# Linear attention heads: gate pieces and the next head's decay chain placed between a head's tiles, queries and keys in two buffers

**Trace summary.** How to read it: one execution, slowest core, us unless ns; L and a number is a source line. 1 busy time by engine, 2 the same in 40 slices (tenths; PEclk the granted TensorE clock), 3 DMA queues, 4 the chain that set the end, 5 groups by cost and what they waited for, 6 DMA issues and landing times.

```text
span 2741.6 us, 43071 instructions
## 1 busy us (share of the span) xinstructions
PE 2480.1 (90%) x16835; PEld 2187.5 (80%) x16835; DVE 1345.9 (49%) x2739; ACT 690.5 (25%) x1197; POOL 747.9 (27%) x578
## 2 busy tenths in 40 slices
PE   5968999995989998989889884999999999999996
PEld 5958889995878887867666664999989898898984
DVE  5147999997377775234444445324221322213227
ACT  3134121111335554122233333102201111011111
POOL 4311222321210100334411110326533334334343
PEclk9979999998999999999979995999999999999998
DMA  4242321322321110166644435240101111011101
GB/s 174 100 113 55 96 95 62 112 82 65 113 75 50 54 41 20 63 218 210 219 157 135 135 115 185 97 161 32 47 31 46 46 46 44 33 46 46 46 31 65
DMA packets 147848, 244.08 MB, mean 89 GB/s; under 512 B 42561, under 2 KB 115426, under 8 KB 138338
## 3 DMA queue, kind: packets, MB, share of 16 engines
q1 hardware_dynamic: 114082, 178.86, 20.0%
q0 software_dynamic: 9216, 33.56, 3.5%
q10 hardware_dynamic: 24384, 29.40, 3.0%
HBM read 180.01 MB, written 59.08 MB: 87 GB/s over the span
## 4 chain that ended last, share of the span: by engine, by line
PE 64%; DVE 21%; issue 5%; ACT 2%; DMA 2%; DVEq 2%; SPq 1%; POOL 1%; POOLq 0%; ACTq 0%; PEldq 0%
DVE masks L2025 7%; PE ps L1426 5%; PE ps L1427 5%; PE ps L1425 5%; PE ps L1406 4%; PE ps L1405 4%; PE ps L1407 4%; DVE maskS L2025 3%; PE ps L965 3%; PE ps L1092 3%; PE ps L966 3%; PE ps L967 3%; PE ps L1074 2%; PE ps L856 2%; PE ps L857 2%
## 5 line engine op out<-in xcount | busy, mean ns | idle before, releaser
L441 POOL TENSOR_TENSOR pool_go<-pool_go 128x1 f32<-128x1 f32 x71 | 17.3, 243 | 1622.0 <-PE ps L967 638.1
L2461 DVE TENSOR_TENSOR res<-res,ps 128x512 f32<-128x512 f32 (+1 forms) x270 | 184.8, 687 | 516.6 <-PE ps L1427 516.6
L446 POOL TENSOR_TENSOR w_lo<-raw,w_hi 128x512 fp32r<-128x512 f32 x284 | 374.0, 1348 | 20.5 <-issue 11.0
L965 PE MATMUL ps<-xt_hi,w_hi 128*128 128x368 f32 x768 | 259.9, 338 | 4.5 <-ACT kT L1575 4.4
L966 PE MATMUL ps<-xt_lo,w_hi 128*128 128x368 f32 x768 | 255.2, 332 | 0.0
L967 PE MATMUL ps<-xt_hi,w_lo 128*128 128x368 f32 x768 | 254.2, 331 | 0.0
L1406 PE MATMUL ps<-m_lo,w_hi 128*128 128x368 f32 x720 | 237.9, 330 | 0.0
L1407 PE MATMUL ps<-m_hi,w_lo 128*128 128x368 f32 x720 | 237.4, 330 | 0.0
L1405 PE MATMUL ps<-m_hi,w_hi 128*128 128x368 f32 x720 | 237.3, 330 | 0.0
L1425 PE MATMUL ps<-w_hi,a_hi 128*128 128x512 f32 (+1 forms) x576 | 227.1, 394 | 8.5 <-DVE res L2461 8.5
L1427 PE MATMUL ps<-w_lo,a_hi 128*128 128x512 f32 (+1 forms) x576 | 227.2, 394 | 0.0
(11 more groups left out here) (345 smaller groups left out, 5880.0 us busy)
## 6 DMA issues: line engine op xcount, KB each, us to landing
raw<-w_stream SPq DMA_DIRECT2D x73, 1024.0 KB, 4.9
qT_d<-kT ACTq DMA_DIRECT2D x48, 184.0 KB, 1.9
gate_d<-kT ACTq DMA_DIRECT2D x48, 184.0 KB, 1.9
gst<-gate_d SPq DMA_DIRECT2D x16, 552.0 KB, 4.7
gvog_d<-kT ACTq DMA_DIRECT2D x64, 128.0 KB, 1.9
qraw<-qT_d SPq DMA_DIRECT2D x64, 128.0 KB, 3.0
part_d<-gst SPq DMA_DIRECT2D x8, 552.0 KB, 3.4
pst<-part_d SPq DMA_DIRECT2D x8, 552.0 KB, 5.9
```

What stands on the lines that cost most here:

```text
L446: last = pool.tensor_tensor(w_lo[:, s, part], raw[:, s, part], w_hi[:, s, part].bitcast(F32), ALU.subtract)
L965: pe.matmul(out, hi, xt_hi[:, k, cols], start=k == 0, stop=False)
```

**Starting point.**

- time, median of 3 runs: 2747.19 us
- the profiled execution, its own time: 2743.32 us
- span of the profiled execution: 2741.6 us
- mean granted TensorE clock: 0.959
- TensorE busy with matmuls: 2480.1 us, 90% of the span
- VectorE busy: 1345.9 us, 49%
- ScalarE busy: 690.5 us, 25%
- GpSimd busy: 747.9 us, 27%
- first and last gate-piece matmul of line 1226: 1387.7 and 1611.7 us

**Reference program.**

```python
loga = jax.nn.log_sigmoid((a1 @ w_gla_a2) + b_gla_a) / GLA_TAU       # 4 heads of 128
gates = jax.nn.sigmoid(gt)
...
def gla_chunked(q, k, v, loga, s0, chunk):                            # chunk 64, q and k 128 wide, v 256
    q = q * DK ** -0.5
    b = jnp.cumsum(loga, axis=2)
    b_last = b[:, :, -1:]
    q_d = q * jnp.exp(b)
    k_d = k * jnp.exp(-b)
    attn = jnp.where(causal, jnp.einsum('bnchd,bnshd->bnhcs', q_d, k_d), 0.0)
    o_intra = jnp.einsum('bnhcs,bnshv->bnchv', attn, v)
    u = jnp.einsum('bnchd,bnchv->nbhdv', k * jnp.exp(b_last - b), v)
    decay = jnp.exp(b_last)
    def step(s, xs):
        d, uc = xs
        return d * s + uc, s
    s_final, s_prev = lax.scan(step, s0, (decay, u))
    o_inter = jnp.einsum('bnchd,nbhdv->bnchv', q_d, s_prev)
    return o_intra + o_inter, s_final
...
merged = gates[:, :, 0] * (att @ w_proj_attn) + gates[:, :, 1] * (gla @ w_proj_gla)
```

**Change tried.**

`gq`, `gk`, `kd` and `dec` become pairs of buffers, indexed by `h % 2`. The 24 gate pieces are no longer six for each head: six come before the first head's tiles, then 5, 5, 4 and 4 during the tiles of heads 0 to 3. They are cut into steps of three matmuls, which `pa_steps` spreads over the tiles, between the product of scores and values and the product of queries and state. The logits and the decay chain of head h+1 run during the tiles of head h, one part after each tile. Values for the next head are loaded tile by tile, gate rows one by one. The scores have one bank in place of two, since the pieces take bank 1; `sx` starts at another of its four slots in each head; and the output's square goes to a buffer of its own, `zd`.

```diff
+PA_SHARE = (6, 5, 5, 4, 4)
+
+
+def pa_first(h):
+    return sum(PA_SHARE[:h + 1])
+
+
+def pa_steps(h, n):
+
+    total = KC * PA_SHARE[h + 1]
+    return total * (n + 1) // 10 if h == GH - 1 else total * max(n - 1, 0) // 8
+
+
+def pa_tile(p):
+
+    if p < PA_SHARE[0]:
+        return -1
+    h = next(h for h in range(GH) if p < pa_first(h + 1))
+    return 10 * h + next(n for n in range(10) if pa_steps(h, n) >= KC * (p + 1 - pa_first(h)))
...
+            ("dec", [P, 2, 25]), ("bd64", [TS, CH]), ("ostg", [P, 2, DV]), ("gst", [P, 2, T]),
+            ("gq1", [P, T]), ("gk1", [P, T]), ("kd1", [P, T]), ("zd", [P, DV]))
+        gqs, gks, kds = [gq, gq1], [gk, gk1], [kd, kd1]
...
+            load_qk(0)
+            sp.dma_start(gv[:, 0:8, :], gvog_d[0:SEQ, 0:DV].rearrange("(t p) c -> p t c", p=P)).then_inc(gv_in, 16)
+            sp.dma_start(gv[0:META, 8, :], gvog_d[SEQ:TP, 0:DV]).then_inc(gv_in, 16)
...
+            load_s0(0)
+            sp.wait_ge(ga_in, 32)
+            load_qk(1)
...
+                for n, (i, at0, r) in enumerate(GT):
                     e = 10 * h + n
                     sp.wait_ge(ga_oe, e + 1)
                     sp.dma_start(o_d[at0:at0 + r, DV * h:DV * h + DV], ostg[:r, e % 2, :]).then_inc(ga_oo[e % 2], 16)
-                    if n == 0:
-                        sp.wait_ge(pa_ev, 6 * (h + 1))
-                        for c in range(2):
-                            at0 = P * (2 * h + c)
-                            sp.dma_start(part_d[at0:at0 + P, :], gst[:, c, :]).then_inc(pa_out, 16)
-                        load_unit(U_PG + h, (U_PG + h) % 2, U_PG + h - 1)
-                    if n == 3 and h + 1 < GH:
-                        sp.wait_ge(pa_out, 32 * (h + 1))
-                        load_head_gates(h + 1)
+                    if n < 9 and h + 1 < GH:
+                        sp.dma_start(gv[:r, i, :], gvog_d[at0:at0 + r, DV * (h + 1):DV * (h + 2)]).then_inc(gv_in, 16)
+                    for m in range(2, KC):
+                        if pa_tile(3 * m + 2) == e - 1:
+                            store_row(m)
+                        if pa_tile(3 * m + 2) == e - 2 and m + 2 < KC:
+                            sp.wait_ge(pa_out, 16 * (m + 1))
+                            load_gate_row(m + 2)
+                    for g in range(GH - 1):
+                        if max(pa_tile(6 * g + 5) + 3, 2) == e:
+                            load_unit(U_PG + g, (U_PG + g) % 2, U_PG + g - 1)
+                    if n == 2 and h:
+                        sp.wait_ge(ga_so, 32 * h)
...
+                        load_s0(h)
+                if h + 2 < GH:
+                    load_qk(h + 2)
                 sp.wait_ge(ga_s, 26 * (h + 1))
-                sp.dma_start(st_p[h, :, :], sx[:, 0, :]).then_inc(ga_so, 16)
+                sp.dma_start(st_p[h, :, :], sx[:, h % 4, :]).then_inc(ga_so, 16)
                 sp.dma_start(st_s[:, h, :, :].rearrange("b p v -> p b v"), s0[:, :, :]).then_inc(ga_so, 16)
+                if h + 1 < GH:
+                    load_samples_v(h + 1)
...
+                p, k = step // KC, step % KC
+                h, q = p // 6, p % 6
                 s = (U_PA + h) % 2
-                if q == 0:
+                if q == 0 and k == 0:
                     pe.wait_ge(w_split, U_PA + h + 1)
-                if 6 * h + q >= 2:
-                    pe.wait_ge(pa_ev, 6 * h + q - 1)
-                out, cols = ps[:, 3 if q % 2 else 7, 0:N3], slice(N3 * (q % 3), N3 * (q % 3) + N3)
-                for k in range(KC):
-                    at0 = (KC * (q // 3) + k) * P
-                    hi, lo = w_hi[:, s, at0:at0 + P], w_lo[:, s, at0:at0 + P]
-                    pe.matmul(out, hi, xt_hi[:, k, cols], start=k == 0, stop=False)
-                    pe.matmul(out, hi, xt_lo[:, k, cols], start=False, stop=False)
-                    last = pe.matmul(out, lo, xt_hi[:, k, cols], start=False, stop=k == KC - 1)
-                last.then_inc(unit_done if q == 5 else pa_mm, 1)
-
-            for h in range(GH):
-
-                project(h, 0)
-                project(h, 1)
-                if h == 0:
-                    pe.wait_ge(ga_set, 48)
-                else:
-                    pe.wait_ge(ga_head, h)
-                for n in range(3):
-                    last = pe.matmul(ps[:, n, 0:N3], wa2[:, DK * h:DK * h + DK], a1T[:, N3 * n:N3 * n + N3],
+                if p >= 2 and k == 0:
+                    pe.wait_ge(pa_ev, p - 1)
+                out, cols = ps[:, 1 if q % 2 else 7, 0:N3], slice(N3 * (q % 3), N3 * (q % 3) + N3)
+                at0 = (KC * (q // 3) + k) * P
+                hi, lo = w_hi[:, s, at0:at0 + P], w_lo[:, s, at0:at0 + P]
+                pe.matmul(out, hi, xt_hi[:, k, cols], start=k == 0, stop=False)
+                pe.matmul(out, hi, xt_lo[:, k, cols], start=False, stop=False)
+                last = pe.matmul(out, lo, xt_hi[:, k, cols], start=False, stop=k == KC - 1)
+                if k == KC - 1:
+                    last.then_inc(unit_done if q == 5 else pa_mm, 1)
...
+                gq, gk, kd = gqs[h % 2], gks[h % 2], kds[h % 2]
+                if e:
+                    pe.wait_ge(ga_am, e)
+                if e >= 2:
+                    pe.wait_ge(ga_kn, e - 1)
+                if n in (0, 9):
+                    pe.matmul(ps[:r, 0, 0:r], kd[:, at0:at0 + r], gq[:, at0:at0 + r], start=True, stop=True)
...
+            for step in range(2 * KC):
+                project(step)
+            pe.wait_ge(ga_set, 48)
+            logits(0, ((0, 2), (1, 3), (2, 4)))
+            for step in range(2 * KC, KC * PA_SHARE[0]):
+                project(step)
+            pe.wait_ge(ga_ready, 1)
+            intra(0, 0)
+            for h in range(GH):
+                gq, done = gqs[h % 2], 0
                 for n in range(10):
-                    i, at0, r = order[n]
+                    i, at0, r = GT[n]
                     e = 10 * h + n
                     if n == 0:
-                        pe.wait_ge(pa_ev, 6 * (h + 1))
+                        pe.wait_ge(gv_in, 32 + 144 * h)
                     if n < 9:
-                        intra(n + 1)
+                        intra(h, n + 1)
+                    if n == 0 and h + 1 < GH:
+                        pe.wait_ge(pa_ev, pa_first(h))
+                        logits(h + 1, ((0, 1), (1, 7)))
                     pe.wait_ge(ga_am, e + 1)
                     pe.wait_ge(ga_kn, e + 1)
+                    if n == 1 and h + 1 < GH:
+                        pe.wait_ge(ga_z, 2 * h + 2)
+                        logits(h + 1, ((2, 1),))
+                    if n == 2 and h + 1 < GH:
+                        pe.wait_ge(ga_z, 2 * h + 3)
+                    todo = range(KC * pa_first(h) + done, KC * pa_first(h) + pa_steps(h, n))
+                    done = pa_steps(h, n)
                     if n == 9:
                         pe.wait_ge(ga_q, h + 1)
+                        pe.wait_ge(ga_set, 48 + 32 * (h + 1))
                         pe.wait_ge(ga_oe, e)
                         out = ps[:TS, 6, 0:DV]
                         pe.matmul(out, at[:TS, e % 2, :], gvs[:, :], start=True, stop=False)
@@ -1288,6 +1352,11 @@
                                 last = pe.matmul(ps[:, 4 + half % 2, DV * m:DV * m + DV], kem[:, b, :], gvs[:, :],
                                                  start=True, stop=True)
                             last.then_inc(ga_u, 1)
+                            for step in todo[len(todo) * half // 4:len(todo) * (half + 1) // 4]:
+                                project(step)
+                        if h + 1 < GH:
+                            pe.wait_ge(ga_ready, h + 2)
+                            intra(h + 1, 0)
                         continue
 
                     if n:
@@ -1307,15 +1376,19 @@
                         pe.wait_ge(ga_oe, e)
                     if n == 0:
                         pe.matmul(ps[:r, 6, 0:DV], at[:r, e % 2, 0:r], gv[:r, 8, :], start=True, stop=True).then_inc(ga_o, 1)
+                        for step in todo:
+                            project(step)
                     else:
                         for c in range(2):
                             rows = slice(CH * c, CH * c + CH)
                             pe.matmul(ps[rows, 6, 0:DV], at[rows, e % 2, :], gv[rows, i, :], start=True, stop=False)
+                        for step in todo:
+                            project(step)
                         pe.wait_ge(ga_s, 26 * h + 2 * n)
                         for c in range(2):
                             rows, chunk = slice(CH * c, CH * c + CH), 2 * (n - 1) + c
                             last = pe.matmul(ps[rows, 6, 0:DV], gq[:, at0 + CH * c:at0 + CH * c + CH],
-                                             sx[:, chunk % 4, :], start=False, stop=True)
+                                             sx[:, (h + chunk) % 4, :], start=False, stop=True)
                         last.then_inc(ga_o, 1)
...
+            def z_out(h, ready, parts):
```

(182 more changed lines are left out.)

77 lines of the change are left out of this document (22 added, 55 removed).

**Predicted.** The prediction took the four strictly serial linear-attention heads as the bound, with idle TensorE time in the tile phases deciding the gain. 88 - 78 + 36 - 6 = 40 us gained gave 2707 us, range 2688 to 2728.

**Effect.** Change in run time: +0.71%.

| | before | after |
|---|---|---|
| time, median of 6 runs | 2744.24 us | 2763.49 us |
| span of the profiled execution | 2741.6 us | 2759.8 us |
| first gate piece to the loads after barrier 5 | 266.2 us | 279.9 us |
| those loads to the first gate load of the next stage | 46.4 us | 47.3 us |

The kernel became slower by 0.7%: ratio 1.0071, 95% interval 1.0057 to 1.0086, 19 us in the medians. Of the 18.2 us between the two profiled spans 13.7 lie in the stage that was changed and 0.9 just behind it; further on 0.3 come back. The other 3.9 lie ahead of the stage, in code that is the same: its first gate piece starts at 1387.2 us before and at 1391.2 after, and in two other runs that also leave the code ahead of it alone at 1386.8 and 1391.1.

A forecast was written before the change was run, and what follows sets the result against it.

The forecast's parts named there:

- The balance of moved work: Linear attention heads: 29.4 us leaves each of three head switches, 88 us; 78 us of pieces and logits enters tile phases.
- the overlap: Tile phases: of 78 us of moved TensorE work, 36 us hides in time TensorE loses there.
- a wait of half a microsecond per tile for the running state: Tile phases: over 36 tiles some 16 us of TensorE waiting, of which 15 would be hidden.
- the clock, which was to rise in the tile phases: Stretches granted 0.76 rise once dense matmuls fill them: 4 us a phase, 16 in all, 12 counted as hidden.
- waits for the output copy: Tile phases: TensorE waits 9.0 us in all, and moved work hides all 9.
- The chain beside the tiles: VectorE's long operations stand ahead of state updates: 2 us in each of three heads, 6 in all.
- The way to a loss that was foreseen: One scratch bank, VectorE's long operations, late stores: tiles 1.5 us longer, nothing hidden, 44 us loss, 2791 us; slower: chance 0.03.

**Why the prediction was wrong.**

**The main cause.** 18 gate pieces, 24 dense matmuls each, were moved from between the heads, where they ran beside the decay chain, into the tile phases, where TensorE had no free time for them. A full-clock tile took 2.24 us without and 4.87 us with 15 of these matmuls, which by themselves take 2.5 us. With the chain of heads 1 to 3 cut to near nothing, the first head took 59.2 us with the matmuls and 41.8 with an eighth of them, 17.4 us less for 17.5 us of matmuls, both at a clock of 0.87 to 0.88. In the next two heads the clock fell to 0.66 and 0.71 without the matmuls, and the three heads became shorter by only 9.7 us on average; lengths times clocks, an estimate, give 15.9 us for 16.3 of matmuls. Cutting these pieces to an eighth made the changed kernel 42 us faster and the kernel before not at all (2721.3 and 2745.3 us, one run each). And the changed kernel with its chain cut, pieces whole, still took 2750.7 us against 2741.8 for the kernel before: the new order is slower even when it leaves out the chain of three heads.

**The balance of moved work was right.** The prediction took 29.4 us out of each of three head switches, 88 in all, and put 72 us of matmuls and 6 of logits back into the tile phases. The trace bears out the sizes: a switch of about 30 us was filled with 24 us of pieces and 2 of logits, so TensorE was without a matmul for only 2 to 3 us of it. That left a possible gain of 10 us before anything else.

**The step that failed** is the overlap: of the 78 us of moved matmuls and logits, 36 were to fall into time that TensorE loses in the tile phases. Next to none did. TensorE was without a matmul for 15.7 us of the four tile phases before (136.6 us) and for 19.4 us of the four heads after (230.5 us). The 36 us had three terms.

- 15 us for a wait of half a microsecond per tile for the running state. It was 0.08 us a tile at most, some 2.5 us over 32 tiles: the products ahead of the wait took 0.66 us, and 0.58 where the state had long been ready. The row that was read is one of the weight loader, idle for 0.46 us while the matmuls ahead of it streamed. This was the costliest misreading.
- 12 us for the clock, which was to rise in the tile phases. It hardly did: it was 0.89 over all four heads (lengths times clocks, 204.5 of 230.5 us) against 0.87 in the tile phases before (119.5 of 136.6), so what was lost to it rose from 17.1 to 26.0 us; with the stretches between the heads it was 0.91 before (206.8 of 227.6). In the first three heads the pieces begin only in the third tile, and the stretches around the second tile were still granted 0.50 (1434.0 to 1446.0, 1496.0 to 1504.5 and 1556.0 to 1566.0 us).
- 9 us of waits for the output copy. These did go, but others came: 5.1 us for key copies, 3.6 for the copy of the logits, and 7.3 at the sample tile where there had been 4.8.

**The chain beside the tiles** was put at 2 us in each of three heads. With the chain cut, the whole kernel took 12.8 us less, about 4 a head, so the size was too small by half. The mechanism was right only in part: TensorE waited for state updates behind the chain's long operations for 1.0 us in all. More of it lies at the sample tile (7.3 us with the chain, 3.8 without) and in waits for key copies on ScalarE (5.1 and 3.7).

**The way to a loss that was foreseen**, one scratch bank for the scores, VectorE's long operations and late stores lengthening each tile by 1.5 us, is not the one that came: at full clock a tile was 0.13 us longer than its matmuls, and TensorE's waits before the next scores, where the one bank would show, were 2.0 us in all.

**What was not seen**: ScalarE takes two sigmoids, one on a row that waits for a store and a load, ahead of the first head's first key copy. TensorE waits there 5.6 us. With these sigmoids moved the wait vanished but the kernel took 2761.6 us, within 2 us of the changed kernel; in the profiled execution the two middle heads took 9.4 us more, at a granted clock of 0.75 in one of them. So this wait stands in the trace but is not shown to cost the kernel its length.

**The sum as measured**, from the first tile to the last sample products: 227.6 us before, 239.0 after (1423.0 to 1662.0). By the prediction's own terms, 88 less 78 leaves 10 us; nothing hidden, 12.8 for the chain, 7.3 for the late first head (8.5 us from its first scores to its first product of keys and values, 1.2 before) and 2.3 at the end of the stage make a loss of 12.4, an estimate, for the 13.7 measured in the stage. Lengths times clocks give 206.8 before and 204.5 after, plus the 8.5 us of the late start; that is 6 more, and the other 5 of the 11 are the lower clock. The 2.3 us at the end: the last piece now ends with the last tile, and GpSimd's split of weights that waits for it runs ahead of the barrier, 1662.6 to 1669.6 us. How the loss of 11 us divides between chain, logits, late start and clock is not fully settled, since the runs gave each kernel its own clock.

The Trainium skill, "Perfetto Trace Analysis", section Identifying the Most-Contended Engine, says that matmul busy time is no good measure of how near TensorE is to its limit, and to go by the flops achieved and by the busy share of weight loads. By the loads the tile phases of before had room (15.46 of 34.40 us busy, 45%, against 24.84 of 29.80 between the heads), and by matmuls they had little (31.01 of 34.40). Here the matmul rows were the better guide: a group of four matmuls of 256 fp32 columns took 0.65 us, the loads of its weights 0.20. The flops achieved were not worked out.

**What to carry to other kernels.**

Before work is moved into another stretch, ask what TensorE did in the stretch that is removed: a gap of 30 us that holds 26 of dense matmuls is worth 4, not 30. And a bubble has to be read on the matmul rows: an idle weight loader between matmuls that touch each other is no room. The check is one subtraction on the timeline, start plus duration against the next start. As the ends are modelled, it is worth a second one: the time from start to start against the same pair where nothing had to be waited for (here 0.66 against 0.58 us).

Here the long chain on other engines was a good neighbour for dense matmuls (cutting 63 us of them between the heads gained nothing) and a poorer one for short dependent tiles (some 4 us a head). A change that separates such a pair has to find the dense matmuls a neighbour that is as idle.

**What the runs showed of the hardware.**

- Fewer matmuls were mostly, not always, answered with a lower clock. With the pieces cut to an eighth, the granted clock of the three heads with the chain fell from 0.86-0.92 to 0.74-0.76; without the chain it stayed at 0.87 in the first head and fell to 0.66 and 0.71 in the next two; in the last head, with the chain elsewhere kept, it rose from 0.90 to 1.00. 378 matmuls fewer (63 us at 0.167) shortened the kernel by 42 us only, for which waits for the state (13.8 us) are a reason beside the clock.
- GpSimd stretched VectorE's operations on SBUF data. Beside a split of weights, three subtractions took 4.16 us in place of 1.45 and, in the changed kernel, three copies of 128x16 took 2.49 us at 1589.23 in place of 0.31. The Trainium skill, "SBUF — State Buffer", section "SBUF: two separate sides", says that VectorE and GpSimd share a pair of ports under an exclusive lock for a whole instruction, for VectorE operations with two inputs in SBUF or in a two-port mode. The trace agrees: beside the same split a product with two inputs in SBUF took 2.30 us in place of 1.31, and one that reads PSUM kept its 0.54.
